# Cache pages of the attention on four column tiles, queries stationary, later keys summed by a scan

## The diff under test

Page scores now keep the 16 query columns of a pair of heads stationary and stream 256 keys; four pairs go to four column tiles of 32 and two such sets fill the bank, so queries and heads lie on the partitions and keys on the free axis. R becomes a scan on DVE over reversed keys, begun from a total over the new tokens, which PE makes once (`new_totals`), and the page sums on PE are gone. The weights are then transposed back on PE, evicted by DVE, multiplied with the values on four column tiles, evicted by ACT and transposed once more. The tiles of page work on DVE and ACT have 128x512 elements (two halves of 256) where they had 128x256. The bias of each row comes by 16 small DMAs from GpSimd. The prompt's operations keep their order; the page's steps are placed anew between them. The core of the diff:

```diff
-        q_cols = r.take("q_cols", [P, NQ + P - 2 * TD])
-        q_blocks = q_cols[:, 0:NQ].rearrange("p (f b h t) -> p f h b t", f=NP, b=NB, h=2)
+        q_cols = r.take("q_cols", [P, NQ])
...
+        new_cols = Region(split0, split1 - size([P, 2, ZW])).take("new_cols", [TS, NB, NP, 32])
...
-            nc.gpsimd.memset(zb_cols[:], 0.0).then_inc(at["zero"], 1)
+            nc.gpsimd.memset(bias_rows[:], 0.0).then_inc(at["zero"], 1)
+            nc.gpsimd.memset(new_cols[:], 0.0).then_inc(at["zero"], 1)
             nc.gpsimd.memset(q_cols[:], 0.0).then_inc(at["zero"], 1)
-            nc.gpsimd.tensor_scalar(minus_tril[:], tril[:], -1.0, 0.0, ALU.mult, ALU.add).then_inc(at["minus"], 1)
-            nc.gpsimd.tensor_scalar(minus_ones[:], ones[:], -1.0, 0.0, ALU.mult, ALU.add).then_inc(at["minus"], 1)
-            pool.wait_ge(at["zero"], 2)
-            pool.wait_ge(at["minus"], 2)
+            nc.gpsimd.tensor_scalar(minus_tril[:], tril[:], -1.0, 0.0, ALU.mult, ALU.add).then_inc(at["made"], 1)
+            nc.gpsimd.tensor_scalar(minus_ones[:], ones[:], -1.0, 0.0, ALU.mult, ALU.add).then_inc(at["made"], 1)
+            pool.wait_ge(at["zero"], 3)
+            pool.wait_ge(at["made"], 2)
...
+            after(pool, "keepn")
+            for a in range(2):
+                nc.gpsimd.tensor_copy(new_cols[:, :, :, a * TD:(a + 1) * TD], ls_new[:, a::2].rearrange("p f (b t) -> p b f t", t=TD)
+                                      ).then_inc(at["made"], 1)
+            for x in range(HB):
+                p0, c = x % NP // 2 * 32 + x % 2 * TD, x // NP
+                nc.gpsimd.dma_start(bias_rows[p0:p0 + TD, c:c + 1], A["b_bias"][0, x:x + 1].partition_broadcast(TD)).then_inc(col_in, 16)
...
+            def page_softplus(n):
+                act.wait_ge(at["zc_page"], 2 * n + 2)
+                nc.scalar.activation(ls_page[:], ls_page[:], ACT.Exp).then_inc(at["e_page"], 1)
+                act.wait_ge(at["e_page"], n + 1)
+                nc.scalar.activation(ls_page[:], ls_page[:], ACT.Ln, bias=1.0).then_inc(at["l_page"], 1)
+
             def page_weights(n):
                 act.wait_ge(at["sub_page"], n + 1)
-                nc.scalar.activation(zb_page[:], zb_page[:], ACT.Exp).then_inc(at["att_page"], 1)
+                for c in range(2):
+                    nc.scalar.activation(att_page[:, c], att_page[:, c], ACT.Exp, bias=bias_rows[:, c:c + 1]).then_inc(at["att_page"], 1)
+
+            def page_rows(n):
+                act.wait_ge(at["o_page"], n + 1)
+                act.wait_ge(at["o_tr"], n)
+                nc.scalar.activation(o_rows[:], ps[:, PAGE_BANK, 0:2 * P].rearrange("p (c n) -> p c n", n=P), ACT.Copy
+                                     ).then_inc(at["o_ev"], 1)
...
-                if n:
-                    page_output(n - 1)
                 k_copy(n, 2)
                 if n + 1 < NP:
                     exps(n + 1, BANK_A, 3)
                     high_parts(n + 1, BANK_B + (BANK_C,), 0)
+                if n:
+                    page_rows(n - 1)
                 act.wait_ge(at["o_head"], n + 1)
                 nc.scalar.activation(hid_hi[:, n, 0:TP], ps[:, O_BANK], ACT.Copy).then_inc(hid_hi_done, 1)
                 if n + 1 < NP:
                     lns(n + 1, BANK_A, 3)
-                act.wait_ge(at["zc_page"], n + 1)
-                nc.scalar.activation(ls_page[:], ls_page[:], ACT.Exp).then_inc(at["e_page"], 1)
-                act.wait_ge(at["e_page"], n + 1)
-                nc.scalar.activation(ls_page[:], ls_page[:], ACT.Ln, bias=1.0).then_inc(at["l_page"], 1)
+                if n:
+                    page_output(n - 1)
+                page_softplus(n)
                 if n + 1 < NP:
                     high_parts(n + 1, BANK_A, 3)
             page_weights(NP - 1)
+            page_rows(NP - 1)
...
-            def page_sub(n):
-                dve.wait_ge(at["r_page"], n + 1)
-                tt(zb_page[:], zb_page[:], ps[:, PAGE_BANK, NPG * PGC:].rearrange("p (n x) -> p n x", n=NPG), ALU.subtract
-                   ).then_inc(at["sub_page"], 1)
+            def page_capped(n):
+                dve.wait_ge(at["z_page"], n + 1)
+                for c in range(2):
+                    nc.vector.tensor_scalar(ls_page[:, c], page_z[:, c], bias_rows[:, c:c + 1], SOFTPLUS_CAP, ALU.add, ALU.min
+                                            ).then_inc(at["zc_page"], 1)
+
+            def page_sums(n):
+                dve.wait_ge(at["l_page"], n + 1)
+                for c in range(2):
+                    nc.vector.scalar_tensor_tensor(ls_page[:, c], page_z[:, c], bias_rows[:, c:c + 1], ls_page[:, c], ALU.add, ALU.max
+                                                   ).then_inc(at["max_page"], 1)
+                for c in range(2):
+                    dve.wait_ge(at["max_page"], 2 * n + c + 1)
+                    newest_first = ls_page[:, c, ::-1]
+                    nc.vector.tensor_tensor_scan(r_page[:, c, ::-1], newest_first, newest_first, new_r[:, n, c:c + 1], ALU.add, ALU.max
+                                                 ).then_inc(at["r_page"], 1)
+                dve.wait_ge(at["r_page"], 2 * n + 2)
+                dve.wait_ge(at["att_tr"], n)
+                tt(att_page[:], page_z, r_page[:], ALU.subtract).then_inc(at["sub_page"], 1)
+
+            def page_keys(n):
+                dve.wait_ge(at["att_tr"], n + 1)
+                dve.wait_ge(at["o_page"], n)
+                nc.vector.tensor_copy(att_keys[:], ps[:, PAGE_BANK].rearrange("p (c g n) -> p c g n", c=2, g=NPG)).then_inc(at["att_ev"], 1)
 
             def page_output(n):
-                dve.wait_ge(at["o_page"], n + 1)
+                dve.wait_ge(at["o_tr"], n + 1)
                 for a in range(2):
                     rows_ = slice(a * HD, (a + 1) * HD)
-                    last = tt(o_sum[rows_], ps[rows_, PAGE_BANK, 0:PGC].rearrange("p (f h t) -> p f h t", h=2, t=TD)[:, :, a],
+                    last = tt(o_sum[rows_], ps[rows_, PAGE_BANK, 2 * P:].rearrange("p (f x) -> p f x", x=32)[:, :, a * TD:(a + 1) * TD],
                               o_new[rows_, :, n], ALU.add)
...
             for n in range(NP):
                 if n:
-                    page_sub(n - 1)
+                    page_sums(n - 1)
                 else:
                     after(dve, "rn", "maskn")
                     done("subn", tt(zb_new[:], zb_new[:], zn, ALU.subtract))
@@ -1836,35 +1885,34 @@
                     for a in range(2):
                         nc.vector.tensor_copy(o_new[a * HD:(a + 1) * HD].rearrange("p f b t -> p f (b t)"), sample_tiles(a)
                                               ).then_inc(at["new_out"], 1)
+                    after(dve, "totn")
+                    nc.vector.tensor_copy(new_r[:], ps[:, PAGE_BANK, 0:2 * NB].rearrange("p (b c) -> p b c", c=2)).then_inc(at["new_out"], 1)
                 k_copy(n, 1)
                 if n + 1 < NP:
                     near(capped, n + 1, at["zc"])
                 if n:
-                    page_output(n - 1)
+                    page_keys(n - 1)
                 if n + 1 < NP:
                     near(softplus, n + 1, at["max"])
-                if n:
-                    page_output_lo(n - 1)
                 k_copy(n, 3)
                 if n + 1 < NP:
                     far(capped, n + 1, at["zc"])
                     low_parts(n + 1, BANK_B + (BANK_C,), 0)
+                if n:
+                    page_output(n - 1)
                 dve.wait_ge(hid_hi_done, s.n["hid"] + n + 1)
                 tt(hid_lo[:, n, 0:TP], ps[:, O_BANK], hid_hi[:, n, 0:TP].bitcast(F32), ALU.subtract).then_inc(hid_done, 1)
                 if n + 1 < NP:
                     far(softplus, n + 1, at["max"])
-                dve.wait_ge(at["z_page"], n + 1)
-                for pg in range(NPG):
-                    last = tt(zb_page[:, pg].rearrange("p (h t) -> p h t", t=TD),
-                              ps[:, PAGE_BANK, pg * PGC:(pg + 1) * PGC].rearrange("p (h t) -> p h t", t=TD), lowered(bias_b[:], TD), ALU.add)
-                last.then_inc(at["zb_page"], 1)
-                dve.wait_ge(at["zb_page"], n + 1)
-                nc.vector.tensor_scalar(ls_page[:], zb_page[:], SOFTPLUS_CAP, None, ALU.min).then_inc(at["zc_page"], 1)
-                dve.wait_ge(at["l_page"], n + 1)
-                tt(ls_page[:], ls_page[:], zb_page[:], ALU.max).then_inc(at["max_page"], 1)
+                if n == 0:
+                    dve.wait_ge(col_in, 32 + 16 * HB)
+                page_capped(n)
+                if n:
+                    page_output_lo(n - 1)
                 if n + 1 < NP:
                     low_parts(n + 1, BANK_A, 3)
-            page_sub(NP - 1)
+            page_sums(NP - 1)
+            page_keys(NP - 1)
...
+            def new_totals():
+
+                pe.wait_ge(at["made"], 4)
+                for n in range(NB):
+                    for c in range(2):
```

(95 more changed lines are left out.)

## The program it belongs to

```python
def _stick_breaking(q, k, v, bias, q_start):
    """z_ts = q_t.k_s/sqrt(d) + bias_h; A[t,s] = sigmoid(z_ts) * prod_{s<j<t} (1 - sigmoid(z_tj)),
    s < t only; o_t = sum_s A[t,s] v_s."""
...
        z = jnp.einsum('bqhd,bkhd->bhqk', q[:, s0:s1].astype(f32), kb.astype(f32)) * scale + bias_f
...
        mask = k_pos[None, :] < q_pos[:, None]
        log_keep = jnp.where(mask, jax.nn.log_sigmoid(-z), 0.0)
        after = lax.cumsum(log_keep, axis=3, reverse=True) - log_keep
        att = jnp.where(mask, jnp.exp(jax.nn.log_sigmoid(z) + after), 0.0)
        outs.append(jnp.einsum('bhqk,bkhd->bqhd', att.astype(v.dtype), vb))
```

## Where the time went without the edit

| | before |
|---|---|
| median of 3 runs | 2954.9 us (2954.09 to 2958.28) |
| the profiled execution | 2962.85 us, span 2961.1 us |
| PE busy | 2837.6 us, 96% |
| DVE busy | 1362.1 us, 46% |
| ACT busy | 936.1 us, 32% |
| granted PE clock over the span | 0.977 |

### Its profile

The page is one execution under the profiler, slowest core; times in us unless marked ns, Lnnn a source line. Parts: engine busy times, 40 slices in busy tenths (PEclk is TensorE's granted clock), DMA queues, the critical chain, the costliest instruction groups (busy, mean ns, idle before and its releaser), DMA issues.

```text
span 2961.1 us, 50021 instructions
## 1 busy us (share of the span) xinstructions
PE 2837.6 (96%) x20872; PEld 2723.7 (92%) x20872; DVE 1362.1 (46%) x1714; ACT 936.1 (32%) x1335; POOL 261.6 (9%) x289
## 2 busy tenths in 40 slices
PE   8999999997999799999999999999989999999997
PEld 8999999995888599999999999999967789999997
DVE  4434357744545454343464443434546534333354
ACT  4222234424333232122232332212336623222234
POOL 2000012201233310000010000000100010000011
PEclk9999999998999799999999999999989999999999
DMA  4222322210011222222222422222302222232221
GB/s 131 72 84 85 85 71 85 85 52 18 17 31 38 66 85 85 82 78 82 74 83 71 143 85 74 82 85 78 107 15 86 86 94 77 86 85 85 82 67 68
DMA packets 306837, 225.63 MB, mean 76 GB/s; under 512 B 8014, under 2 KB 300287, under 8 KB 306687
## 3 DMA queue, kind: packets, MB, share of 16 engines
q1 hardware_dynamic: 306512, 224.26, 24.9%
q10 hardware_dynamic: 162, 0.04, 0.0%
q0 software_dynamic: 64, 0.00, 0.0%
HBM read 212.14 MB, written 12.13 MB: 76 GB/s over the span
## 4 chain that ended last, share of the span: by engine, by line
PE 89%; DVE 6%; ACT 2%; issue 1%; POOL 1%; DMA 1%; SPq 0%; DVEq 0%; POOLq 0%; ACTq 0%
PE ps L490 76%; PE ps L1474 2%; PE ps L1423 2%; PE ps L1938 1%; DVE ls L1763 1%; PE ps L1945 1%; DVE w_lo L451 1%; POOL dx L725 1%; DVE ls_lo L1770 1%; PE ps L1979 0%; PE ps L1334 0%; DVE ls L1756 0%; PE ps L1482 0%; PE ps L1248 0%; PE ps L1220 0%
## 5 line engine op out<-in xcount | busy, mean ns | idle before, releaser
L490 PE MATMUL ps<-hx_hi,w_hi 128*128 128x320 f32 (+1 forms) x3986 | 859.5, 297 | 11.8 <-DVE hx_lo L2056 7.1
L490 PE MATMUL ps<-hx_lo,w_hi 128*128 128x320 f32 (+1 forms) x3986 | 859.1, 296 | 0.0
L490 PE MATMUL ps<-hx_hi,w_lo 128*128 128x320 f32 (+1 forms) x3986 | 844.7, 293 | 0.0
L441 ACT ACTIVATE w_hi<-raw 128x1024 fp32r<-128x1024 f32 (+2 forms) x378 | 381.8, 1012 | 1284.9 <-PE ps L490 1280.0
L490 PEld LDWEIGHTS ps<-hx_hi,w_hi 128*128 128x128 f32 x3986 | 604.7, 188 | 14.6 <-issue 7.0
L490 PEld LDWEIGHTS ps<-hx_lo,w_hi 128*128 128x128 f32 x3986 | 615.9, 190 | 0.0
L490 PEld LDWEIGHTS ps<-hx_hi,w_lo 128*128 128x128 f32 x3986 | 609.0, 188 | 0.0
L451 DVE TENSOR_TENSOR w_lo<-raw,w_hi 128x1024 fp32r<-128x1024 f32 (+2 forms) x378 | 469.3, 1242 | 114.2 <-ACT w_hi L441 113.9
L490 PE MATMUL ps<-hid_hi,w_hi 128*128 128x320 f32 (+1 forms) x1664 | 358.3, 297 | 12.9 <-DVE of L1198 8.4
L490 PE MATMUL ps<-hid_lo,w_hi 128*128 128x320 f32 (+1 forms) x1664 | 357.5, 297 | 0.0
L490 PE MATMUL ps<-hid_hi,w_lo 128*128 128x320 f32 (+1 forms) x1664 | 356.1, 295 | 0.0
(11 more groups left out here) (402 smaller groups left out, 2489.6 us busy)
## 6 DMA issues: line engine op xcount, KB each, us to landing
raw<-in_ffn_w_in SPq DMA_DIRECT2D x176, 512.0 KB, 4.9
raw<-in_ffn_w_out SPq DMA_DIRECT2D x64, 512.0 KB, 4.2
raw<-in_a_w_in SPq DMA_DIRECT2D x33, 512.0 KB, 4.1
raw<-in_ffn_w_out SPq DMA_DIRECT2D x32, 384.0 KB, 3.5
raw<-in_ple_w_gate SPq DMA_DIRECT2D x16, 512.0 KB, 4.0
raw<-in_w_kv SPq DMA_DIRECT2D x16, 512.0 KB, 3.8
k_page<-in_cache_k SPq DMA_DIRECT2D x16, 512.0 KB, 4.6
v_page<-in_cache_v SPq DMA_DIRECT2D x16, 512.0 KB, 4.1
```

The lines of the kernel that those rows point to most:

```text
L441: nc.scalar.activation(w_hi[:, m, 0:k], s.view(m, slot), ACT.Copy).then_inc(w_hi_done, 1)
L490: last = nc.tensor.matmul(TILE[m][:, c0:c1], w[:, m, k], h[:, k, c0:c1], start=k == 0 and a == 0, stop=k == k_all - 1 and a == 2)
```

## Timing with the edit

Change in run time: +0.9%.

Six runs of each kernel on the same chips: 2985.74 us (2978.43 to 2991.94) after the change, 2956.91 us (2954.09 to 2966.38) before. The ratio is 1.009, 95% interval 1.0069 to 1.0111: slower. The profiled execution has a span of 2985.8 us where the kernel before had 2961.1.

A forecast was written before the change was run, and what follows sets the result against it. Rounds were taken as bound by a VectorE-ScalarE chain, partly shadowing page products. Six rounds add 13 us, the start 3, the end returns 4: 12 us; a lower clock adds about 8, giving 2975 us, range 2950 to 3004.

The forecast's parts named there:

- 21 us for the six rounds (13 and 8): Rounds 1 to 6: about 2.2 us growth per round, 13 in all, plus about 8 in all for a lower clock.
- Shorter page scores bring nothing in a round: Rounds 1 to 6: shortening page scores (3.84 us per sample) alone gains nothing; scores end at 2312.24, low parts at 2311.93.
- 7 us less for TensorE: TensorE, per round: about 3 us of page scores, 3 us of page outputs and the page sums go.
- More work on VectorE and ScalarE: Per round: added VectorE passes, scans, subtraction and eviction, and doubled ScalarE page passes, cost about 2.5 and 1.3 us.
- The page weights make the first key eviction about 3.5 us late: ScalarE's list: page weights ahead of the first key eviction wait for maxima, scans and subtraction, near 3.5 us later.
- the output's transposes the weighing 1.5 to 2 us: TensorE's list: page output transposes ahead of the last weighing wait for a ScalarE eviction, 1.5 to 2 us later.
- 3 us come back: Each round: about 3 us regained where page outputs no longer stand in TensorE's list.
- The lower clock adds 1 to 2 us per round: TensorE waits over a third of each round; a lower clock over part adds 1 to 2 us each, about 8 in all.
- The start adds 3 us: Start of the attention: totals and bias columns add 3 us.
- The last round and the tail give back 4 us: End of the attention: the last round and the tail return 4 us.
- The way to the other side: Page-weight waits fit in slack, TensorE's 7 us shorten each round by about 1.5 us, time 2940 us; faster 0.12.

## Looking back

### Why the direction was right, and which sizes were off

**The outcome and its main cause.** The change made the kernel 0.9% slower (2985.74 us against 2956.91). The attention runs in eight rounds, one for each pair of prompt heads and, beside it, one sample's cache pages. In the traces it grew by 24.9 us: 19.5 in the six full rounds, 6.9 at its start, 1.2 in the last round, less 2.6 in the tail. The main cause is the order in the engines' lists: two steps of the page's longer chain stand ahead of steps on the prompt's chain. ScalarE's page weights, which now wait for maxima, scans and a subtraction, stand ahead of the eviction of the first key group, and TensorE waits 2.01 us for it; they stood there before too, when no such wait shows in a full round. TensorE's transposes of the page output, which are new, stand ahead of the prompt's last weighing (its weights times the values), and ScalarE's eviction of the prompt output starts 2.69 us late. With the key eviction alone moved ahead, the six rounds fell from 163.4 to 148.6 us, with no work removed. With both moved they took 146.9 us, and the whole attention lost 15.6 of the 24.9 us. The rest of the loss in the rounds is the clock that the waits bring: with both moved and the clock kept at 1.00 by idle transposes the rounds took 135.8 us, below the 143.9 us before the change. The loss at the start is another matter, told below.

**The forecast of 2975 us, range 2950 to 3004, slower at 0.80.** The direction held and the time lies in the range. In the traces the rise was 24.7 us where 20 was forecast; by the medians 28.8. Term by term: 21 us for the six rounds (13 and 8) where 19.5 were measured, 3 at the start against 6.9, and 4 given back at the end against 1.5.

**"Shorter page scores bring nothing in a round, for the low parts end at the same time."** As a reading of the trace before this is right (the two end 0.3 us apart), but no run shortened the page scores alone, and in the changed kernel the tie is gone: behind the late weighing the page scores end some 4 us after the low parts. What held is the wider point, that time taken from TensorE does not shorten a round by itself: in a full round its busy time fell from 23.25 to 20.33 us while the round grew by 2.94. The four column tiles themselves paid: the page outputs went from 3.7 to 1.07 us a sample and the page scores from 3.84 to 1.06 at full clock. The Trainium skill, "TensorEngine Tiling (Array Packing)", section "Theoretical Speedup", gives up to 4 times where the small dimension is at most 32; the outputs' 3.5 times agrees with that. The forecast's 7 us less for TensorE left out the new transposes, 0.60 and 0.44 us a round.

**More work on VectorE and ScalarE, 2.5 and 1.3 us per round.** Measured 2.7 and 0.95. The additions that the forecast lists for VectorE come to 3.3 us (four passes of 474 ns, two of 692); it does not say what it took off for the work that goes. The scan was taken as "at least" the 474 ns of a plain pass and took 733. The Trainium skill, "DVE: opcode table, instruction layouts, handler registers and perf-mode slots", section "Datapath and trigger behaviour", says that the built-in scan runs at half throughput; the trace agrees, as a scan of 256 columns (733 ns) takes about as long as a plain pass of 512 (743), where a plain pass of 256 takes 476. This work was not the cause: all of it is in the kernel with both moves and idle transposes, whose rounds take 22.42 us.

**The page weights make the first key eviction about 3.5 us late, the output's transposes the weighing 1.5 to 2 us, and 3 us come back.** The mechanism is the one that the runs showed, the sizes were off in parts that cancelled. The first cost 2.01 us. The second cost 1.55 us at full clock (so long ScalarE's eviction of the prompt output still waited when idle transposes filled TensorE's wait and the weighing ran at full speed). What came back is at least 24.0 less 22.42, or 1.6 us, about half of what was forecast. Sum at full clock: 2.0 us where 2.2 was forecast; that they agree is luck.

**The lower clock adds 1 to 2 us per round.** In the change it adds about 1.15 on the way to the eviction of the prompt output: the last weighing took 1.98 instead of 1.08 us in all six rounds and the transposes before it 0.69 instead of 0.44, right after the wait of 3.88 us. TensorE was idle a quarter of a round (6.67 of 27 us) where over a third was forecast. The forecast took the clock as a surcharge. It proved to be tied to the order as well: with each wait removed the low stretch moved to other products. With both moves the rounds spread from 22.18 to 26.09 us, and idle transposes in one of the waits alone, with the order left as it was, gave 26.06 to 29.88. Of the kernels with the new page work only the one with both moves and idle transposes around those of the page output had a clock of 1.00 in every window from 2249 to 2357 us. The Trainium skill, "TensorE: Matmul & The Clock Gate", section "HAM oscillation — how this bites in real kernels", describes a loop whose waits for DMA bring the low level back at every step; the changed kernel agrees with it at the wait of 3.88 us, and the kernel with both moves, where some rounds keep the clock, does not do so at every step.

**The start adds 3 us.** This is the worst-sized term: it added 6.86. The scan of each sample begins from totals over the new tokens, which TensorE makes once at the start. These products have one moving column, but each loads 128 columns of weights, and they stand on the chain after VectorE's eviction, at a clock of 0.53: 6.78 us in a row. Leaving out the totals of seven of eight samples took the first stretch from 54.7 to 49.3 us, where it was 47.8 before the change. That leaves 1.5 us, most of it the totals kept, so the bias columns by small DMAs cost nothing that shows.

**The last round and the tail give back 4 us.** They gave 1.5: the tail 2.6, while the last round grew by 1.2, as both waits act there too (with the key eviction moved ahead it fell from 18.45 to 15.96 us). The tail's chain of scan, subtraction, weights, two sets of transposes and two evictions left little of what the products saved.

**The way to the other side, 2940 us with the waits lost in slack.** It did not come: the waits lie on the chain. By its own terms (1.5 us in each of six rounds, 3 more at the start, 4 less at the end) it would be about 2945 us. But a shorter round was there, 1.6 us a round, once order and clock were mended; with the totals' 6.9 us unmended the whole was then 0.16% faster than before the change (ratio 0.9984, 0.997 to 0.9997).

**What stays open.** The medians differ by 28.8 us and the traces by 24.7; the rest was not traced to a stretch. Why some rounds of the same kernel lose the clock and their neighbours do not was not settled. Idle transposes in both long waits, with the order of the change left as it is, were not run, so what the clock alone costs in that order is known only up to the eviction of the prompt output.

### What to carry to other kernels

When a side chain becomes longer, look at what stands behind each of its steps in every engine's list, and move the steps of the main chain ahead: one swapped pair of lines, ScalarE's key eviction ahead of its page weights, was worth 15 us in six rounds here. Count time freed on TensorE as a gain only where nothing else ends last; where it turned into waits here, it also cost the clock of the products that follow (a weighing of 1.98 us instead of 1.08). The set of products with a single moving column was to be priced by its weight loads and the clock it finds, not by its columns: 6.7 of its 6.8 us were weight loads, at a clock of 0.53.

### What the runs showed of the hardware that had not been expected

- A `tensor_tensor_scan` of 128x256 fp32 took 733 ns where a `scalar_tensor_tensor` of that shape took 476 and one of 128x512 took 743.
- A product with one moving column and 128 columns of weights, in fp32, shows as two records and took 0.42 us (6.78 us for 16) at a granted clock of 0.53.
- Work that is read by nobody made the kernel faster: 30 idle transposes per round, about 3.7 us of TensorE, took the six rounds of the kernel with both moves from 146.9 to 135.8 us, with the clock at 1.00. The same kind of filler in one of several waits of the changed kernel made the rounds longer, 172.1 us against 163.4.
